# Experts' rows stored by token and choice and added on VectorE, instead of accumulated in memory by the DMA

## The chip, the cores and the metric

The kernel runs on one core of a Trainium2 chip. The metric is the device time of one execution in microseconds (us), the median of several runs. The names of the engines in the profile: PE is TensorE (matmuls; PEld its weight loads), DVE is VectorE, ACT is ScalarE, POOL is GpSimd, SP is SyncE, which here only issues DMAs. A name with q (SPq, PEq) is the sequencer of the engine.

## What is computed

One step of a two-layer network on 384 tokens (128 of a prompt, 256 of a sample), 1024 channels wide. Each layer has a mixer part (a recurrence, window attention, pooling, neighbourhood attention, merged by gates) and then a mixture of experts, the part that matters here:

```
scores = sigmoid(tok @ w_router);  idx = top_k(scores + b_router, 4)
gate   = 2.5 * scores[idx] / sum(scores[idx])
routed = sum over the 4 chosen experts e: ((silu(tok @ w_eg[e]) * (tok @ w_eu[e])) * gate) @ w_ed[e]
shared = (silu(tok @ w_sg) * (tok @ w_su)) @ w_sd
x      = x + g2 * (routed + shared)
```

There are 32 experts with 256 hidden channels each; an expert's weights are 3 MB (2 MB up, 1 MB down), all in 32-bit floats. So 1536 rows (384 tokens, 4 choices) of 4 KB go out of the experts per layer.

## The kernel before

**Units and pairs.** Experts work on units of 64 rows (HB). Two units are a pair, and there are 19 pairs (`NPAIR`), 38 static units (`NSTAT`); the seven experts with the most tokens get a whole pair each, and 24 get one unit. The remaining one and what does not fit goes into late rounds, a loop whose count is known at run time, entered at unit 18; in this data it runs once per layer. A table on the chip gives, for each slot of each unit, the token (`row_index`), the place where its output goes (`sum_index`) and the gate (`unit_gate`). Slots without a token have an index out of range, and the indirect DMA leaves them out.

**The loop, unit by unit.** POOL gathers the token rows of a pair from memory (`gather`, line 679). TensorE transposes them (`turned`), multiplies with the up weights (`up`, line 839 waits for its bank, and the lines ahead of the call for the weights), ScalarE takes the silu, VectorE multiplies with the gate (`weighted`, line 2121), TensorE transposes (`hidden`) and multiplies with the down weights (`down`). VectorE copies the product into `Y[u % 2]` (`unit_rows`, line 2127; 128 partitions: 64 rows in two halves of 512 channels). POOL then issues an indirect DMA that adds these half rows to a sum in memory (`add`, line 689): `sum_d[0]` for even units, `sum_d[1]` for odd ones and for the last two that go this way. An index occurs once within a DMA; between DMAs on one sum `added` waits until the one before has landed. The last pair (units 36 and 37) does not go to memory: its rows are put into the result by a product with a one-hot matrix (`last_hot`, `Ylast`).

**Weights.** SP loads them in the order in which TensorE uses them, four slots of 2 MB for up weights (line 561), four of 1 MB for down weights (line 646). A load waits until TensorE has freed its slot; the same four large slots later take the weights of the modulation (`mods`: `TAIL_MODS` and `NORM_MODS`, two blocks of 2 MB each, at the end of layer 0 for layer 1) and of the input projection (`w_in`).

**End of a layer.** SP fetches the first sum as three tiles of 128 tokens x 1024 channels (`sums_back`, line 567) when the even units are done, in layer 0 between `TAIL_MODS` and `NORM_MODS`; ScalarE fetches the second (line 1601) when all are done. VectorE adds the first (line 2178), in layer 0 then evacuates the modulation blocks, adds the second tile by tile (line 2185) and signals each to TensorE, which transposes the result onto the last pair's product. VectorE adds it to `xT` (line 1971), and the next layer's norm begins, or the output is stored.

**Zeroing.** Both sums are zeroed by ScalarE's DMAs (line 1391) at the start of each layer, ahead of the evacuation of the projections.

**Tables.** `unit_indices` (lines 2139 to 2143) turns the product of one-hot matrices into the index tables and signals POOL; the entries come from three multiplications (line 2103).

## Time and profile before

| | us |
|---|---|
| median of 3 runs (lowest, highest) | 1715.04 (1708.27, 1716.25) |
| the profiled execution's own time | 1716.38 |
| its span, first to last instruction | 1714.2 |
| PE busy | 1556.8 (91%) |
| DVE busy | 546.2 (32%) |
| ACT busy | 393.2 (23%) |
| POOL busy | 217.9 (13%) |

The DMA engines moved 385.9 MB, 225 GB/s over the span. The table's shares are averages over stages of very different kinds: expert loops lie at about 560 to 850 us (layer 0) and 1404 to 1700 us (layer 1), the mixers before them. A busy share or a DMA share slightly over 1 comes from packets that overlap.

### The profile page before, as it was taken

Reading aid. Unit: us, or ns where it says so; the run is one execution under the profiler, and the core shown is the slowest. Engines: PE = TensorE matmul, PEld = TensorE weight load, DVE = VectorE, ACT = ScalarE, POOL = GpSimd, SP = SyncE. Lnnn points to the kernel's source line nnn. Section 1 sums busy time; section 2 is a strip of 40 time slices with the busy share of each in tenths; the row PEclk is TensorE's granted clock in tenths of the full one; section 3 lists DMA queues with packets and bytes.
Section 4 is the critical chain, followed back from the end, with each engine's and each line's share of the span. In section 5 each row is a group of like instructions: output and inputs, shape, how many; then the busy total and the mean of one; then the engine's idle time right before and its main releaser. Section 6 shows DMA issues by size and latency. Waiting matters only on the chain. (4 is left out here: it accounts for less than half of the span.)

```text
span 1714.2 us, 27417 instructions
## 1 busy us (share of the span) xinstructions
PE 1556.8 (91%) x9656; PEld 959.3 (56%) x9656; DVE 546.2 (32%) x1359; ACT 393.2 (23%) x855; POOL 217.9 (13%) x178
## 2 busy tenths in 40 slices
PE   4999989999999988888779999899999898888897
PEld 3665656655555555455446656566555555555454
DVE  3056654311135111111161557543111531111114
ACT  3143325500121111111122332453001311111110
POOL 0003200000001232232100032000000013232320
PEclk8999999999999999999979999999999999999999
DMA  9713345542437999999983024416144199999994
GB/s 357 261 61 99 63 147 179 182 144 99 146 123 304 333 384 382 359 376 394 366 298 136 26 98 102 135 72 209 50 147 158 47 365 361 389 369 354 382 381 164
DMA packets 167093, 385.90 MB, mean 225 GB/s; under 512 B 21036, under 2 KB 58924, under 8 KB 166576
## 3 DMA queue, kind: packets, MB, share of 16 engines
q1 hardware_dynamic: 143456, 340.28, 53.7%
q0 software_dynamic: 16992, 24.96, 6.0%
q10 hardware_dynamic: 6512, 18.90, 3.0%
q8 instruction: 81, 1.33, 0.3%
q14 instruction: 52, 0.43, 0.1%
HBM read 375.42 MB, written 31.98 MB: 238 GB/s over the span
## 5 line engine op out<-in xcount | busy, mean ns | idle before, releaser
L788 PE MATMUL ab<-hT,slot 128*128 128x384 f32 x1344 | 452.4, 492 | 10.3 <-PEq L816 6.8
L788 PEld LDWEIGHTS ab<-hT,slot 128*128 128x128 f32 x1344 | 255.9, 192 | 187.9 <-issue 20.1
L788 PE MATMUL vb<-slot,arena 128*64 128x256 f32 x2560 | 303.3, 391 | 61.9 <-PEq L839 61.8
L788 PEld LDWEIGHTS vb<-slot,arena 128*64 128x64 f32 x2560 | 203.2, 140 | 144.9 <-issue 80.7
L689 POOL DMA_INDIRECT expert_sums<-arena,sum_index x72 | 112.9, 1568 | 360.7 <-POOLq L688 189.1
L2121 DVE SCALAR_TENSOR_TENSOR arena<-vb,unit_gate,arena 128x128 f32<-128x128 f32 x80 | 28.1, 351 | 377.3 <-DVEq L2120 377.3
L788 PE MATMUL ab<-slot,hT 128*128 128x384 f32 (+1 forms) x384 | 118.1, 463 | 0.0
L788 PE MATMUL vb<-nat,arena 128*64 128x512 f32 (+2 forms) x464 | 111.1, 537 | 1.8 <-PEq L951 1.2
L822 PEld LDWEIGHTS ab<-con,arena 128*128 128x128 f32 x532 | 60.3, 145 | 77.9 <-issue 76.7
L1417 ACT ACTIVATE con<-ab,sm 128x384 f32<-128x384 f32 x64 | 37.3, 583 | 288.4 <-ACTq L1324 288.2
L788 PE MATMUL vb<-yT,slot 128*128 128x384 f32 x288 | 103.2, 487 | 0.0
L788 PEld LDWEIGHTS ab<-slot,hT 128*128 128x128 f32 x384 | 71.6, 190 | 41.9 <-issue 4.6
L1537 ACT ACTIVATE arena<-vb 128x128 f32<-128x128 f32 x80 | 22.2, 278 | 312.6 <-ACTq L1536 312.6
L822 PE MATMUL ab<-con,arena 128*128 128x128 f32 x532 | 84.1, 289 | 9.5 <-PEq L797 9.5
L1853 DVE TENSOR_TENSOR con<-vb,con 128x384 f32<-128x384 f32 x48 | 26.8, 559 | 206.6 <-DVEq L1621 206.2
L2127 DVE COPY arena<-vb 128x512 f32<-128x512 f32 x80 | 55.4, 692 | 113.4 <-DVEq L2126 113.4
L788 PE MATMUL vb<-arena 64*32 64x128 f32 (+4 forms) x920 | 77.1, 360 | 12.0 <-PEq L1071 7.7
L788 PE MATMUL vb<-merged,slot 128*128 128x384 f32 x256 | 83.0, 487 | 1.1 <-PEq L797 1.1
L733 POOL TENSOR_TENSOR arena<-arena 128x256 f32<-128x256 f32 x2 | 2.1, 1050 | 635.0 <-POOLq L732 635.0
L1544 ACT ACTIVATE arena<-ab 128x512 f32<-128x512 f32 x80 | 47.3, 597 | 151.2 <-ACTq L1324 151.2
L788 PEld LDWEIGHTS vb<-yT,slot 128*128 128x128 f32 x288 | 54.6, 190 | 37.9
L788 PE MATMUL vb<-slot,scT 128*32 128x128 f32 x1536 | 49.3, 285 | 21.3 <-PEq L797 21.3
(268 smaller groups left out, 1444.8 us busy)
## 6 DMA issues: line engine op xcount, KB each, us to landing
slot<-in_w_up SPq DMA_DIRECT2D x64, 2048.0 KB
slot<-in_w_mod SPq DMA_DIRECT2D x24, 2048.0 KB
slot<-in_w_mgate SPq DMA_DIRECT2D x32, 1024.0 KB
nat<-in_w_down SPq DMA_DIRECT2D x32, 1024.0 KB, 17.6
slot<-in_w_in SPq DMA_DIRECT2D x10, 2048.0 KB
arena<-in_w_down SPq DMA_DIRECT2D x16, 1024.0 KB, 18.9
hT<-in_w_down SPq DMA_DIRECT2D x16, 1024.0 KB, 20.6
slot<-in_w_out SPq DMA_DIRECT2D x4, 2048.0 KB
```

What stands on the lines that cost most here:

```text
L689: pool.indirect_dma_start(sum_d[b if to is None else to], bass.IndirectOffsetOnAxis(ap=index.bitcast(U32), axis=0), Y[b], None, bounds_che ...
L733: nc.gpsimd.tensor_tensor(a_shared[0], si_shared[0], ups_pair, ALU.mult)
L788: i = nc.tensor.matmul(out, lhsT, rhs, start=start, stop=stop, skip_group_check=True)
L822: last = nc.tensor.transpose(bank[:, P * k:P * k + P], x, ident)
L1417: empty(lambda o: f(gb[u % 2], o[:, 0:T], ACT.Sigmoid, bias=s_("bmg")[:, col:col + 1]))
L1537: return f(si[b], vb[b][:, 0:P], ACT.Silu)
L1544: empty(lambda o: f(XT[b][:, 4 * g:4 * g + 4, :], o[:, :].rearrange("p (a b) -> p a b", b=P), ACT.Copy))
L1853: empty(lambda o: vec.tensor_tensor(g, o[:, 0:T], g, ALU.mult))
L2121: vec.scalar_tensor_tensor(aa[b], vb[b][:, P:2 * P], g, si[b], ALU.mult, ALU.mult)\
L2127: vec.tensor_copy(dst, vb[2 + b][:, :]).then_inc(vfree[2 + b], 1)
```

## The change

The experts' outputs are no longer added in memory. Memory has a place for each token and choice (four blocks of 512 rows of 4 KB, 384 used), so that each output row is written once, by a plain indirect store; the index now holds choice x 512 + token. The late rounds store too. The last two units ahead of the last pair (34 and 35) still accumulate, in a third buffer of their own. At the end SP fetches twelve tiles (three per choice) and three late ones, all on its own queue, and VectorE adds them: choice 0 between unit 36's and unit 37's weighting, choice 1 ahead of the copies of the last pair's rows, choice 2 behind them, then the late tiles, then choice 3, whose additions TensorE waits for. Tiles share six buffers, so choices 2 and 3 are fetched when choices 0 and 1 have been added. In layer 0 the first six tiles now stand ahead of `TAIL_MODS` on SP's queue, the rest between `TAIL_MODS` and `NORM_MODS`. The zeroing (all four choices and the late buffer) moves behind the projections. TensorE's program is the same.

```diff
-FAR = 4096
+CSTRIDE = 512
+FAR = TOPK * CSTRIDE + CSTRIDE - 1
...
+        choice_d = nc.dram_tensor("choice_rows", [TOPK * CSTRIDE * 2, D // 2], F32, kind="Internal").ap()
+        late_d = nc.dram_tensor("late_sums", [T * 2, D // 2], F32, kind="Internal").ap()
+        choice_rows = choice_d.rearrange("(k r h) n -> k r (h n)", k=TOPK, h=2)
+        late_sums = late_d.rearrange("(r h) n -> r (h n)", h=2)
...
-        acc_second = merged_flat.rearrange("p (t n) -> p t n", n=D)
-        acc_now = [sum_d[b].rearrange("(k t p) n -> t p k n", k=2, p=P) for b in range(2)]
+        tiles = [XG[(NPAIR - 5 + t) % DEEP] for t in range(NT)] + [merged_flat[:, D * t:D * t + D] for t in range(NT)]
+        late_tiles = [XG[(NPAIR - 1) % DEEP]] + [XT[q % 2].rearrange("p a b -> p (a b)") for q in (NPAIR - 2, NPAIR - 1)]
...
-            def sums_back():
-
-                sp.wait_ge(routed_done[0], 1).then_inc(routed_done[0], -1)
+            def choice_tiles(first, last):
+
+                if first == 0:
+                    sp.wait_ge(choices_stored, 1).then_inc(choices_stored, -1)
+                for i in range(first, last):
+                    b = i % (2 * NT)
+                    if i >= 2 * NT:
+                        sp.wait_ge(tile_read, 1).then_inc(tile_read, -1)
+                    sp.dma_start(tiles[b], choice_rows[i // NT, P * (i % NT):P * (i % NT) + P, :]).then_inc(tile_in[b], 16)
+
+            def late_tiles_back():
+
+                sp.wait_ge(late_sums_done, 1).then_inc(late_sums_done, -1)
                 for t in range(NT):
-                    sp.dma_start(acc_first[t].rearrange("p (k n) -> p k n", k=2), acc_now[0][t]).then_inc(first_acc_in, 16)
+                    if t == NT - 1:
+                        sp.wait_ge(last_up_read, 1).then_inc(last_up_read, -1)
+                    sp.dma_start(late_tiles[t], late_sums[P * t:P * t + P, :]).then_inc(late_tiles_in, 16)
+
+            def rest_of_sums():
+                choice_tiles(2 * NT, 3 * NT)
+                late_tiles_back()
+                choice_tiles(3 * NT, TOPK * NT)
...
+                    choice_tiles(0, 2 * NT)
                     mods(TAIL_MODS)
-                    sums_back()
+                    rest_of_sums()
                     mods(NORM_MODS)
...
-            sums_back()
+            choice_tiles(0, 2 * NT)
+            rest_of_sums()
...
-            def add(index, b, out, to=None):
+            def store(index, b, out):
 
                 pool.wait_ge(yj_ready, 1).then_inc(yj_ready, -1)
-                pool.indirect_dma_start(sum_d[b if to is None else to], bass.IndirectOffsetOnAxis(ap=index.bitcast(U32), axis=0), Y[b], None,
+                pool.indirect_dma_start(choice_d, bass.IndirectOffsetOnAxis(ap=index.bitcast(U32), axis=0), Y[b], None,
+                                        bounds_check=TOPK * CSTRIDE * 2 - 1, oob_is_err=False).then_inc(out, 16)
+
+            def add_late(index, b, out):
+
+                pool.wait_ge(yj_ready, 1).then_inc(yj_ready, -1)
+                pool.indirect_dma_start(late_d, bass.IndirectOffsetOnAxis(ap=index.bitcast(U32), axis=0), Y[b], None,
                                         bounds_check=2 * T - 1, oob_is_err=False, compute_op=ALU.add).then_inc(out, 16)
...
-                                add(sum_now[:, b:b + 1], b, late_sums_out)
+                                store(sum_now[:, b:b + 1], b, late_sums_out)
...
                     if u >= NSTAT - 4:
                         added(u - 1)
-                    add(sum_index[:, u:u + 1], u % 2, sums_out[u % 2], 1 if u >= NSTAT - 4 else None)
+                        if u == NSTAT - 4:
+                            pool.sem_inc(choices_stored, 1)
+                        add_late(late_index[:, u - NSTAT + 4:u - NSTAT + 5], u % 2, sums_out[u % 2])
+                    else:
+                        store(sum_index[:, u:u + 1], u % 2, sums_out[u % 2])
...
-                    if u == NSTAT - 5:
-                        pool.sem_inc(routed_done[0], 1)
...
                 added(NSTAT - 3)
-                pool.sem_inc(routed_done[1], 1)
+                pool.sem_inc(late_sums_done, 1)
...
-                for b in range(2):
-                    act.dma_start(sum_d[b], A["zeros"]).then_inc(sums_zeroed, 16)
-
...
                 tell(proj_done)
+                act.dma_start(choice_rows.rearrange("k r n -> r k n")[0:T], A["zeros"].rearrange("r (k n) -> r k n", k=TOPK))\
+                    .then_inc(sums_zeroed, 16)
+                act.dma_start(late_sums, A["zeros"][:, 0:D]).then_inc(sums_zeroed, 16)
                 warm(ACT.Sqrt)
...
-                act.wait_ge(routed_done[1], 1).then_inc(routed_done[1], -1)
-                for t in range(NT):
-                    act.dma_start(acc_second[:, t, :].rearrange("p (k n) -> p k n", k=2), acc_now[1][t])\
-                        .then_inc(acc_in[t], 16)
...
-                for t in range(NT):
-                    k = slice(TOPK * t, TOPK * t + TOPK)
-                    vec.tensor_scalar(unit_token[:, k, :], unit_hot[:, k, :], c_("token")[:, t:t + 1], None, ALU.mult)
+                vec.tensor_tensor(unit_token, unit_hot, c_("choice").unsqueeze(2).to_broadcast([P, n, NUX]), ALU.mult)
...
-                        vec.tensor_scalar(row_index[q, :], o[q, k:NUX:2], float(FAR), None, ALU.add)
-                        vec.tensor_scalar(sum_index[q, :], o[q, 0:NUX], float(FAR + T * k), None, ALU.add)
+                        vec.tensor_scalar(sum_index[q, :], o[q, 0:NUX], FAR + 0.5 * k, 2.0, ALU.add, ALU.mult)
+                    settle()
+                    for k in range(2):
+                        q = slice(HB * k, HB * k + HB)
+                        vec.tensor_scalar(row_index[q, :], sum_index[q, k:NUX:2], 1, CSTRIDE - 1, ALU.logical_shift_right, ALU.bitwise_and)
                     dve.drain().then_inc(table_ready, 1)
+                    vec.tensor_scalar(late_index[:, :], sum_index[:, NSTAT - 4:NSTAT - 2], 2 * CSTRIDE - 1, None, ALU.bitwise_and)
...
+                def add_tiles(k):
+                    for t in range(NT):
+                        b = NT * (k % 2) + t
+                        dve.wait_ge(tile_in[b], 16).then_inc(tile_in[b], -16)
+                        last = vec.tensor_tensor(acc[:, t, :], acc[:, t, :], tiles[b], ALU.add)
+                        if k < 2:
+                            last.then_inc(tile_read, 1)
+                        if k == TOPK - 1:
+                            tell(acc_added)
+                    settle()
...
+                    if u == NSTAT - 2:
+                        add_tiles(0)
+                dve.sem_inc(last_up_read, 1)
                 v.restart()
                 vec.tensor_copy(last_token, row_index[:, NPAIR - 1:NPAIR])
                 settle()
                 for t in range(T // HB):
                     vec.tensor_scalar(last_hot[:, HB * t:HB * t + HB], c_("jobs")[:, 0:HB], last_token, -float(HB * t),
                                       ALU.subtract, ALU.is_equal)
+                add_tiles(1)
                 for k in range(2):
                     out_rows(k, Ylast[:, k, :])
                 tell(last_rows_ready)
-                dve.wait_ge(first_acc_in, 16 * NT).then_inc(first_acc_in, -16 * NT)
-                for t in range(NT):
-                    vec.tensor_tensor(acc[:, t, :], acc[:, t, :], acc_first[t], ALU.add)
-                settle()
+                add_tiles(2)
                 if l == 0:
                     for m in TAIL_MODS:
                         modulated(*m)
+                dve.wait_ge(late_tiles_in, 16 * NT).then_inc(late_tiles_in, -16 * NT)
                 for t in range(NT):
-                    dve.wait_ge(acc_in[t], 16).then_inc(acc_in[t], -16)
-                    vec.tensor_tensor(acc[:, t, :], acc[:, t, :], acc_second[:, t, :], ALU.add)
-                    tell(acc_added)
+                    vec.tensor_tensor(acc[:, t, :], acc[:, t, :], late_tiles[t], ALU.add)
+                settle()
+                add_tiles(3)
...
+    put("choice", (i[:, None, None] + P * np.arange(NT)[None, :, None] + CSTRIDE * np.arange(TOPK)[None, None] - FAR).reshape(P, -1))
...
-    h["zeros"] = np.zeros((2 * T, D // 2), np.float32)
+    h["zeros"] = np.zeros((T, TOPK * D), np.float32)
```

## Rows read from the trace of the kernel before

**Rows 1.** Busy time in two stretches: us, PE, PEld, DVE, ACT, POOL, clock, DMA share, GB/s

```profile
614.00:707.00 93.00, 76.71 (x536) 45.08 (x532) 12.51 (x24) 13.18 (x36) 25.18 (x21) 0.96 1.03 384
1459.00:1555.00 96.00, 80.82 (x556) 48.30 (x552) 13.21 (x25) 13.40 (x37) 27.15 (x21) 0.95 1.03 375
```

**Rows 2.** Timeline of PE: start, us, engine, line, form, count, [idle before]; first the rhythm

```profile
572.80 3.67 PE L788 MATMUL vb<-slot,arena 128*64 128x256 f32 x32 [1.10 <-PEq L839]
...
641.59 5.36 PE L788 MATMUL vb<-slot,arena 128*64 128x256 f32 x32 [3.57 <-PEq L839]
...
679.35 5.29 PE L788 MATMUL vb<-slot,arena 128*64 128x256 f32 x32 [2.35 <-PEq L839]
...
776.39 3.67 PE L788 MATMUL vb<-slot,arena 128*64 128x256 f32 x32 [2.96 <-PEq L839]
...
1484.60 5.36 PE L788 MATMUL vb<-slot,arena 128*64 128x256 f32 x32 [3.54 <-PEq L839]
...
1514.35 5.36 PE L788 MATMUL vb<-slot,arena 128*64 128x256 f32 x32 [2.76 <-PEq L839]
...
1621.80 5.11 PE L788 MATMUL vb<-slot,arena 128*64 128x256 f32 x32 [3.27 <-PEq L839]
```

**Rows 3.** DMA queues, 560 to 830 us, layer 0's expert loop

```profile
DMA packets 30451, 100.37 MB, mean 372 GB/s; under 512 B 4485, under 2 KB 4485, under 8 KB 30427
...
q1 hardware_dynamic: 22939, 89.92, 84.1%
...
q0 software_dynamic: 7488, 10.13, 16.5%
```

**Rows 4.** The software queue, 797 to 823 us: four accumulates, no gather

```profile
q0 software_dynamic: 555, 0.50, 10.9%
```

**Rows 5.** DMA, 547 to 560 us: five gathers, no accumulate; last the us to landing

```profile
DMA packets 1477, 5.10 MB, mean 392 GB/s; under 512 B 234, under 2 KB 234, under 8 KB 1476
...
q0 software_dynamic: 720, 2.12, 41.4%
...
arena<-h_rows,row_index POOLq DMA_INDIRECT x3, 7.7
```

**Rows 6.** End of layer 0: timelines of SP, POOL, DVE, PE; second an issue's landing

```profile
822.93 0.38 SPq L646 DMA_DIRECT2D nat<-in_w_down  x1
...
nat<-in_w_down SPq DMA_DIRECT2D x1, 1024.0 KB, 15.7
...
823.14 1.55 POOL L689 DMA_INDIRECT expert_sums<-arena,sum_index  x1 [5.65 <-POOLq L688]
...
857.34 3.50 DVE L2178 TENSOR_TENSOR yT<-yT,arena 128x1024 f32<-128x1024 f32 x3 [9.09 <-DVEq L2176]
...
865.06 1.23 DVE L2185 TENSOR_TENSOR yT<-yT,merged 128x1024 f32<-128x1024 f32 x1 [0.23 <-DVEq L2184]
...
889.58 9.72 PE L788 MATMUL ab<-hT,slot 128*128 128x384 f32 x24 [1.96 <-PEq L816]
```

**Rows 7.** End of layer 1: timelines of POOL and DVE

```profile
1669.95 1.55 POOL L689 DMA_INDIRECT expert_sums<-arena,sum_index  x1 [5.62 <-POOLq L688]
...
1694.84 3.50 DVE L2178 TENSOR_TENSOR yT<-yT,arena 128x1024 f32<-128x1024 f32 x3 [0.25 <-DVEq L2176]
...
1701.44 1.23 DVE L2185 TENSOR_TENSOR yT<-yT,merged 128x1024 f32<-128x1024 f32 x1 [0.23 <-DVEq L2184]
```

**Rows 8.** ACT behind the projections; ScalarE's queue, 885 to 935 us, both zeroings

```profile
187.99 0.84 ACT L1452 ACTIVATE arena<-arena 128x768 f32<-128x768 f32 x1 [7.24 <-ACTq L1451]
...
q10 hardware_dynamic: 96, 3.15, 15.8%
```

**Rows 9.** The first gather and the first transposes of gathered rows

```profile
543.76 1.20 POOL L679 DMA_INDIRECT arena<-h_rows,row_index  x1 [7.99 <-POOLq L678]
...
555.98 1.04 PE L822 MATMUL ab<-con,arena 128*128 128x128 f32 x8
```

More of the change, by code:

```diff
@@ L54 @@
                ("first", 2 * T), ("nmask", HD), ("wmask", 2 * T), ("cos", 2 * HD), ("sin", 2 * HD),
-               ("inv", 2 * PADU), ("before", P), ("jobs", 80), ("token", NT), ("unit", NE)):
+               ("inv", 2 * PADU), ("before", P), ("jobs", 80), ("token", NT), ("unit", NE), ("choice", NT * TOPK)):
     CN[_n] = (_at, _at + _w)
@@ L314, in build @@
         sum_index = ib("sum_index", [P, NUX], I32)
+        late_index = ib("late_index", [P, 2], I32)
         job_expert = ib("job_expert", [1, NE + 1 + EXTRA], I32)
@@ L319, in build @@
         h2_d = nc.dram_tensor("h2_rows", [T, D], F32, kind="Internal").ap()
-        sum_d = [nc.dram_tensor(f"expert_sums{b}", [2 * T, D // 2], F32, kind="Internal").ap() for b in range(2)]
+        choice_d = nc.dram_tensor("choice_rows", [TOPK * CSTRIDE * 2, D // 2], F32, kind="Internal").ap()
+        late_d = nc.dram_tensor("late_sums", [T * 2, D // 2], F32, kind="Internal").ap()
+        choice_rows = choice_d.rearrange("(k r h) n -> k r (h n)", k=TOPK, h=2)
+        late_sums = late_d.rearrange("(r h) n -> r (h n)", h=2)
         arena = sb("arena", [P, 11520])
@@ L412, in build @@
         last_token = small[:, 60:61]
-        acc_first = [XG[(NPAIR - 5 + t) % DEEP] for t in range(NT)]
         vb = [ctx.enter_context(nc.psum_tensor(f"vb{i}", [P, 512], F32)) for i in range(NBANK)]
@@ L495, in build @@
         at_ready = sem("at_ready")
-        acc_ready = sem("acc_ready")
         chosen_ready = sem("chosen_ready")
@@ L523, in build @@
         yj_free = [sem(f"job_output_free{i}") for i in range(2)]
-        routed_done = [sem(f"first_sums_complete_{e}") for e in ("sp", "act")]
+        choices_stored, late_sums_done = sem("choice_rows_stored"), sem("late_sums_complete")
+        last_up_read = sem("last_pair_read_by_its_up_products")
         last_rows_ready = sem("rows_of_the_last_pair_ready")
-        first_acc_in = sem("first_sums_of_tokens_in")
-        acc_in = [sem(f"sums_of_tokens_in{t}") for t in range(NT)]
+        tile_in = [sem(f"choice_tile_in{i}") for i in range(2 * NT)]
+        tile_read = sem("choice_tile_read")
+        late_tiles_in = sem("late_tiles_in")
         y_ready = sem("y_ready")
```

## The prediction, made before any run of the changed kernel

> **What bounds the kernel now.** I read the stretches of the two expert loops first. In the stretch shown of each loop the DMA engines are busy all the time (share 1.03) at 375 to 384 GB/s, while TensorE is busy 76.7 of 93 us in layer 0 and 80.8 of 96 us in layer 1 [rows 1]. So I asked what TensorE waits for. Its own rhythm has a small gap: ahead of every even unit's up product 1.10 us go by, and the 32 products take 3.67 us. Six long gaps stand out (all shown), and behind five of them the products are longer too, by 1.4 to 1.7 us: the engine comes back at a lower rate [rows 2]. Against the rhythm (the unit at 679 us is an odd one, which has no gap otherwise) they cost 4.2, 4.0 and 1.9 us in layer 0 and 4.1, 3.3 and 3.6 us in layer 1: 21 us, and with a few smaller ones, which I put at 4 us, about 25 us. The same wait stands for loaded weights; since the queue is full there, I read these as weights that come late. They are all that a lighter DMA load can give back inside the loops. Elsewhere the loops run in TensorE's order and no DMA saving shows.
>
> Then the ends of the layers. In layer 0 VectorE waits 9.09 us for the first three sum tiles, until 857.34; its last addition ends at 866.3 [rows 6]. The queue is behind there. In layer 1 nothing is late: the additions run back to back from 1694.84, the last ends at 1702.7 [rows 7], and VectorE's own work is the chain.
>
> **Part 1, the accumulate becomes a store (line 689).** POOL issues the same number of indirect DMAs, so only their DMA time changes. In one loop the software queue took 16.5% of 270 us = 44.6 us for 10.13 MB, the weights 84.1% = 227 us for 89.92 MB, 2.53 us per MB. At the weights' price 10.13 MB are 25.6 us: 19 us too many per layer [rows 3]. Gathers alone (five of them) took 41.4% of 13 us = 5.4 us for 2.12 MB, 2.5 us per MB [rows 5]; four accumulates without a gather took 10.9% of 26 us = 2.8 us for 0.50 MB, 5.7 us per MB [rows 4]. So the excess is the accumulates'. Part of it stays, because rows whose index is out of range still send packets. From the gathers: 16 engines x 5.38 us = 86 us of packet time, 486 large packets at the weights' 158 ns (227 us x 16 / 22939) make 77 us, the rest over 234 small packets is about 40 ns each [rows 3, 5]. 4485 small packets x 40 ns / 16 = 11 us remain; 8 us per layer go, 0.22 us for each of 36 accumulates. Bounds: 0 (a store may cost what the accumulate did; writing to many more places could even cost a little, I allow 3 us) and 19 us.
>
> The Trainium skill ("Collectives: The Full Stack", Part 3's account of why ReduceScatter is half of AllGather) says that an add in the DMA path needs two source reads and measured 1.93 times the copy's cost. By that page the excess would be 0.93 of the payload's time, an estimate of 14 us a layer; the trace's 5.7 against 2.5 us per MB does not contradict it, since it holds the small packets too. This would make the faster rival likelier; no term below uses it.
>
> What 8 us bring: a saving counts only where the queue is full. An accumulate comes every 6.6 us (half of a pair's 13.2), and the queue is full up to the stalls at 614 to 707 and 762 to 776 us in layer 0, likewise in layer 1: some 17 accumulates per layer, so about 4 us per layer come back: **-8 us**. Six or seven more shorten the queue ahead of layer 0's end by 1.5 us, used below. Bounds for the loops: +3 to -25.
>
> **Part 2, the end of layer 0.** Removed: six tiles of 0.52 MB. Added: twelve tiles and three late ones, 7.9 MB, all on SP's queue. At 2.53 us per MB a tile is 1.33 us, a modulation block (2.1 MB) 5.3 us [rows 3].
> SP now waits for the store of unit 33 (issued 823.14, about 8 us to land as now) before the two modulation loads. What is queued behind this wait are those loads; it costs nothing itself, because the down weights issued at 822.93 land only 15.7 us later, at 838.6: the queue has work until then [rows 6]. From 838.6 in queue order: tiles 0 to 2 at 842.6, 3 to 5 at 846.6; less 1.5 us for the lighter queue 845.1; two modulation blocks 855.7; between them ScalarE's parameter loads of layer 1 (0.9 MB, 2.3 us) and the two late accumulates (1 us): 859; tiles 6 to 8 at 863, late tiles 867, tiles 9 to 11 at 871. VectorE: the three late additions 867 to 870.5 (three take 3.50), a drain, then three of 1.46 with their signals: 875.1 against 866.3 [rows 6]: **+8.8 us**. Also late, but inside this: choice 0's additions stand ahead of unit 37's weighting, which is held from 840 to about 843. TensorE's two modulation products wait for their later loads, and need not be done before 863. Behind the tiles follow the norm's two modulation blocks and the first input weights: 871 + 3 x 5.3 = 887, where TensorE asks for those weights at 889.58 today [rows 6], 898 after: covered by 11 us; without that every us would count. Bounds: +3.5 (only VectorE's extra additions after the last rows) to +16.
>
> **Part 3, the end of layer 1.** No weights compete. Unit 33's store is issued at 1669.95, so tiles 0 to 2 come at about 1681 to 1684. VectorE adds them between unit 35's copy and unit 37's weighting, in a gap that it spends waiting today. Choice 1's additions fall into the wait for the last products. After the last rows there were two rounds of three (3.5 and 4.4 us, 1694.84 to 1702.7); now there are three (choice 2, late, choice 3: 3.5 + 3.5 + 4.4) [rows 7]: with the extra drain **+3.9 us**. Its tiles have been asked for by then. TensorE idles 3 us more ahead of the transposes and may come back at half rate, as it does behind the stalls of [rows 2]: **+1 us**, bounds 0 to 2. For the whole end: +3.5 to +8, the upper end with the tiles some 3 us late.
>
> **Part 4, the zeroing.** 3.15 MB per layer move from the start of the layer to the end of the projections and become 7.86 MB. The old place cost nothing on TensorE's path. At the new one the DMA engines are idle. 3.15 MB took 15.8% of 50 us = 7.9 us of engine time, so 7.86 MB take about 20 us [rows 8]; POOL needs the zeros only some 350 us later. ScalarE issues them, and its next work that counts is the square at 187.99 after 7.24 us of waiting [rows 8]. If the queue accepts the descriptors in that time it costs 0, which I take: weights wait 15.7 us in SP's queue [rows 6], which is some 6 MB accepted ahead. Upper bound: ScalarE is held until all is moved, 20 less 9 us = 11 us per layer.
> The Trainium skill ("DMA: Bandwidth & Descriptors", Latency and other measured facts) gives falling rates where streams step through HBM by large powers of two (164 GB/s at 2 MiB). The choices here lie 2 MiB apart. By that page the zeroing would take an estimated 48 us instead of 20 and the hold would be likelier; no run shows it yet.
>
> **Part 5, the tables.** Three multiplications become one, and the index tables get two dependent steps and a drain: the tables are ready about 0.4 us later. The first gather is issued at 543.76 and lands 7.7 us later, at 551.5; TensorE turns its rows at 555.98 [rows 5, 9]. 4 us of cover: 0.
>
> **Sum.** -8 + 8.8 + 3.9 + 1 = +5.7 us. The profiled execution took 1716.4 us and would take 1722; the median of the runs is 1715.0, so I forecast 1720.7.
>
> **Rivals.**
> - Relief is worth more (0.18): the accumulates cost most of the 19 us, so nearly all 25 us of stalls go, and layer 0's queue is 3 us shorter still: -25 + 8.8 - 3 + 4.9 = -14, 1701. For it: five times a stall brings 1.5 us of slow products that go with it. Against: full stretches hold only two thirds of the accumulates.
> - No relief (0.20), the other side: a scattered 2 KB store costs what the accumulate cost, the loops stay as they are, and only the longer ends are left: +8.8 + 1.5 + 4.9 = +15, 1730. It decides as soon as the software queue's share stays at 16%. For it: packets per DMA are few, and many are small.
> - ScalarE held by the zeroing (0.12): its place is the square behind the projections in both layers; from 9 us of holding on each us is lost. Half of the bound, 5.5 us per layer: +5.7 + 11 = +17, 1732. Against: SP's queue takes some 6 MB ahead.
> - My forecast 0.50.
>
> **How the numbers follow.** 0.5%, about what a measurement of this kernel can tell from no change, is 8.6 us: 1706.5 to 1723.6. The forecast's case lies in it and spreads to both sides by a few us; I count it as same. The first rival is faster, the other two slower: 0.18, 0.50, 0.32. The range takes in most of each rival: 1703 to 1735.
>
> **What would show it.** Loops: the software queue's share falls from 16.5% to about 13.5% of the same stretch and half of the long gaps shrink. End of layer 0: from the issue of the last down weights to the end of the last addition 52 us where it was 43.4 [rows 6]. End of layer 1: from unit 33's issue to there 36.7 us where it was 32.8 [rows 7]. ScalarE's square still follows on its input. I am wrong if the gaps vanish altogether, if they stay, or if ScalarE shows a hole behind the projections.

## The result and the profile after

The changed kernel takes 1698.8 us (median of 4 runs), the kernel before 1715.6 us beside it (4 runs, the three of the table above and one more): a ratio of 0.9912, 95% interval 0.9885 to 0.9939. It is faster by about 0.9%; the forecast was 1720.7 us in a range of 1703 to 1735, so it is wrong in sign and the time lies outside the range. In the profiled executions the span went from 1714.2 to 1696.8 us, 17.4 us less.

Where they went, in us, from the two traces (the loops from unit 0's to unit 37's weighting on DVE, the ends from there to the last addition of a tile, all read from the timelines of DVE; so are the loop and end times below; differences are of unrounded times):

| stretch | before | after | difference |
|---|---|---|---|
| start to unit 0 of layer 0 | 564.6 | 565.3 | +0.7 |
| expert loop, layer 0 | 275.4 | 262.1 | -13.2 |
| end of layer 0 | 26.3 | 31.9 | +5.6 |
| to unit 0 of layer 1 | 541.6 | 542.0 | +0.4 |
| expert loop, layer 1 | 278.4 | 263.0 | -15.5 |
| end of layer 1 | 16.3 | 20.6 | +4.3 |
| last addition to the end | 11.5 | 11.8 | +0.3 |

**The loops.** First the busy times in full stretches of both loops, columns as in [rows 1]:

```profile
614.00:707.00 93.00, 81.25 (x606) 48.57 (x603) 13.55 (x26) 14.33 (x39) 21.04 (x25) 1.00 1.03 409
1453.00:1549.00 96.00, 83.71 (x618) 49.45 (x616) 14.59 (x28) 15.49 (x42) 21.00 (x24) 1.00 1.02 405
```

TensorE is busy 81.3 of 93 us where it was 76.7, the clock is at 1.00 where it was 0.96, and the DMA engines move 405 to 409 GB/s where it was 375 to 384. Their share is the same 1.02 to 1.03 as before: this column alone doesn't tell whether weights come late. The waits of PE at the up products over the whole span, after and then before (total us, times, longest):

```profile
PE vb L820 <- PEq L871: 42.0, 38, 1.4
```

```profile
PE vb L788 <- PEq L839: 61.8, 44, 3.6
```

The longest is 1.4 us where it was 3.6: every long gap of [rows 2] is gone, in both layers, and the steps from unit to unit follow TensorE's rhythm (6.03 and 7.17 us, a few 0.2 to 0.3 more), but for the late round and the last pair. The waits fell by 19.8 us; the slow products behind five of the gaps took another 8.1 us [rows 2]. Together that is 27.9 of the 28.7 us that the loops gained.

That the gaps were late weights, as the prediction read them, is an elimination, since the traces hold no landing time of an up weight. Ahead of the gap that ends at 641.59 the bank was free at 636.53 (end of VectorE's weighting) and ScalarE's copy of the gathered rows was done at 638.65; ahead of all six gaps these two were ready 1.7 to 2.9 us before the product. Of what the product waits for, only its weights are left.

The DMA queues in layer 0's loop, which answer to [rows 3], and the median time to landing:

```profile
DMA packets 28486, 101.91 MB, mean 389 GB/s; under 512 B 3651, under 2 KB 3651, under 8 KB 28462
...
q1 hardware_dynamic: 23278, 91.46, 88.5%
...
q0 software_dynamic: 5184, 10.12, 10.3%
...
nat<-in_w_down SPq DMA_DIRECT2D x15, 1024.0 KB, 11.0
...
choice_rows<-arena,sum_index POOLq DMA_INDIRECT x34, 6.5
```

The software queue (POOL's, q0) took 10.3% of 262 us = 27.0 us where it was 44.6 us, for the same 10.12 MB, and sent 5184 packets where it was 7488. That is 17.6 us less; the forecast had 8. In layer 1's loop it is 28.2 us where it was 45.7 (10.7% of 264 us, 16.2% of 282), 17.5 less. A down weight lands 11.0 us after its issue, before it was 17.7.

**The end of layer 0,** SP, DVE and PE, answering to [rows 6]:

```profile
817.74 1.30 SPq L576 DMA_DIRECT2D arena<-choice_rows  x3
...
821.00 4.00 SPq L566 DMA_DIRECT2D slot<-in_w_mod  x2
...
825.10 10.77 SPq L576 DMA_DIRECT2D arena<-choice_rows  x3
...
835.97 2.19 SPq L584 DMA_DIRECT2D arena<-late_sums  x3
...
821.51 0.35 DVE L2147 SCALAR_TENSOR_TENSOR arena<-vb,unit_gate,arena 128x128 f32<-128x128 f32 x1 [5.17 <-DVEq L2146]
...
823.76 3.50 DVE L2190 TENSOR_TENSOR yT<-yT,arena 128x1024 f32<-128x1024 f32 x3 [0.25 <-DVEq L2189]
...
827.47 0.35 DVE L2147 SCALAR_TENSOR_TENSOR arena<-vb,unit_gate,arena 128x128 f32<-128x128 f32 x1 [0.21 <-DVEq L2146]
...
845.08 3.79 DVE L2190 TENSOR_TENSOR yT<-yT,arena 128x1024 f32<-128x1024 f32 x3 [9.39 <-DVEq L2189]
...
851.56 3.50 DVE L2227 TENSOR_TENSOR yT<-yT,arena 128x1024 f32<-128x1024 f32 x3 [1.37 <-DVEq L2225]
...
858.15 1.23 DVE L2190 TENSOR_TENSOR yT<-yT,merged 128x1024 f32<-128x1024 f32 x1 [0.23 <-DVEq L2189]
...
880.81 19.67 PE L820 MATMUL ab<-hT,slot 128*128 128x384 f32 x55 [2.01 <-PEq L848]
```

Tiles 6 to 8 are what VectorE waits 9.39 us for, until 845.08, the late ones 1.37 us more; the last addition ends at 859.4. From the issue of the last down weights (810.99) to there it is 48.4 us, before 43.4; the forecast said 52. TensorE comes to the input weights 53.3 us behind unit 37's weighting (880.81 - 827.47), before 49.6 (889.58 - 839.97).

**The end of layer 1,** DVE and PE, answering to [rows 7]:

```profile
1656.81 0.35 DVE L2147 SCALAR_TENSOR_TENSOR arena<-vb,unit_gate,arena 128x128 f32<-128x128 f32 x1 [5.17 <-DVEq L2146]
...
1660.33 3.80 DVE L2190 TENSOR_TENSOR yT<-yT,arena 128x1024 f32<-128x1024 f32 x3 [1.52 <-DVEq L2189]
...
1664.35 0.35 DVE L2147 SCALAR_TENSOR_TENSOR arena<-vb,unit_gate,arena 128x128 f32<-128x128 f32 x1 [0.21 <-DVEq L2146]
...
1672.78 3.50 DVE L2190 TENSOR_TENSOR yT<-yT,arena 128x1024 f32<-128x1024 f32 x3 [0.25 <-DVEq L2189]
...
1677.17 3.50 DVE L2227 TENSOR_TENSOR yT<-yT,arena 128x1024 f32<-128x1024 f32 x3 [0.90 <-DVEq L2225]
...
1683.76 1.22 DVE L2190 TENSOR_TENSOR yT<-yT,merged 128x1024 f32<-128x1024 f32 x1 [0.23 <-DVEq L2189]
...
1666.38 1.08 PE L820 MATMUL vb<-hT,arena 128*64 128x512 f32 x1 [1.04 <-PEq L1320]
...
1682.26 0.46 PE L820 MATMUL vb<-con,yT 128*128 128x128 f32 x2 [3.98 <-PEq L1344]
```

Three rounds behind the last rows, as forecast, with a wait of 0.90 us for the late tiles. What was not forecast: VectorE waits 1.52 us for choice 0's tiles with unit 37's weighting behind them, so that it comes 7.54 us behind unit 36's (5.96 in layer 0). The last pair's products start at the slow pace of 1.08 us, where the first took 0.61 before; but before it was the later ones that were slow, and all 16 take 5.3 us in both traces, at a mean granted clock of 0.72 (1666 to 1672 us, before 1688 to 1694). From unit 33's issue (1646.52) to the last addition it is 38.5 us, before 32.8; the forecast said 36.7.

**The zeroing,** ACT behind the projections of layer 0 and two landings of its queue, to be read beside [rows 8]:

```profile
177.48 3.97 ACTq L1480 DMA_DIRECT2D late_sums<-in_zeros  x1
...
182.04 1.28 ACT L1365 ACT_TABLE_LOAD   x1 [5.35 <-issue]
...
186.00 0.84 ACT L1484 ACTIVATE arena<-arena 128x768 f32<-128x768 f32 x1 [2.47 <-ACTq L1483]
...
choice_rows<-in_zeros ACTq DMA_DIRECT2D x1, 6144.0 KB, 27.9
...
out_fin<-yT ACTq DMA_DIRECT2D x1, 128.0 KB, 22.0
```

The issue of the second zeroing holds ScalarE's queue for 3.97 us, and the table load comes after an idle 5.35 us; the square at 186.00 still has 2.47 us to wait for its input. The choices' zeros (6.3 MB) take 27.9 us to land, and ScalarE's small store behind them 22.0 us, before 6.6. Beside it there is something that the forecast didn't look for: TensorE idles 1.85 us ahead of its pooling product at 186.08, and the profile names no releaser. Experiment 5 comes back to it.

### The profile page after: what moved, and what is told of

The parts are those of the page before. It is cut to its first block and busy times, and to the rows that moved or that the text cites. A ratio compares the mean times of both kernels' runs of the same rounds, so it can differ in the third digit from the quotient of the medians.

```text
span 1696.8 us, 27495 instructions
## 1 busy us (share of the span) xinstructions
PE 1549.8 (91%) x9656; PEld 956.0 (56%) x9656; DVE 565.9 (33%) x1375; ACT 393.1 (23%) x855; POOL 176.8 (10%) x178
## 5 line engine op out<-in xcount | busy, mean ns | idle before, releaser
L820 PE MATMUL vb<-slot,arena 128*64 128x256 f32 x2560 | 293.5, 382 | 42.0 <-PEq L871 42.0
L820 PEld LDWEIGHTS vb<-slot,arena 128*64 128x64 f32 x2560 | 195.4, 137 | 122.9 <-issue 58.6
L713 POOL DMA_INDIRECT choice_rows<-arena,sum_index x68 | 67.8, 996 | 350.8 <-POOLq L702 163.4
```

The source lines that it names most:

```text
L713: pool.indirect_dma_start(choice_d, bass.IndirectOffsetOnAxis(ap=index.bitcast(U32), axis=0), Y[b], None, bounds_check=TOPK * CSTRIDE * 2 ...
L820: i = nc.tensor.matmul(out, lhsT, rhs, start=start, stop=stop, skip_group_check=True)
```

## Experiments

All ratios are against the kernel before, run beside each kernel.

**1. The accumulate put back into the changed kernel.**

```diff
-  bounds_check=TOPK * CSTRIDE * 2 - 1, oob_is_err=False).then_inc(out, 16)
+  bounds_check=TOPK * CSTRIDE * 2 - 1, oob_is_err=False, compute_op=ALU.add).then_inc(out, 16)
```

> The changed kernel with its 36 stores per layer (late rounds included) turned back into accumulates at the same places; everything else as changed. Theory A (the accumulate's DMA time held up the weights in the loops, and the store freed it): the long gaps come back, the loops take 25 to 29 us more together, so 1724 to 1729 us; the software queue's share of layer 0's loop goes from 10.5% back to about 16.5%. Rival B (the gain came from the moved zeroing or another part): at most 5 us slower than 1698.8.

Measured: 1734.2 us, 1.0123 (1.0082 to 1.0164). Software queue and a down weight's landing in layer 0's loop, PE's waits at the up products, and VectorE's wait for choice 0's tiles ahead of unit 37's weighting in layer 1:

```profile
q0 software_dynamic: 7488, 10.13, 16.1%
...
nat<-in_w_down SPq DMA_DIRECT2D x15, 1024.0 KB, 17.2
...
PE vb L820 <- PEq L871: 60.9, 43, 3.3
...
1695.23 3.75 DVE L2190 TENSOR_TENSOR yT<-yT,arena 128x1024 f32<-128x1024 f32 x3 [5.40 <-DVEq L2189]
```

The loops take 279.0 and 283.8 us, 37.7 more than with the store, the queue's share is back at 16.1% of 275 us = 44.3 us, and the longest wait at 3.3 us. The theory that the gain is the store's holds; the time is some 5 us above its expectation. Not all of the 37.7 us is gaps: with the heavier queue choice 0's tiles come later and hold unit 37's weighting, which comes 8.30 and 11.37 us behind unit 36's where it was 5.96 and 7.54. That makes 6.2 us, about what the expectation left out. With the accumulate the change would be a loss of 1.2%: its other parts cost that.

**2. The store alone in the kernel before.**

```diff
-  bounds_check=2 * T - 1, oob_is_err=False, compute_op=ALU.add).then_inc(out, 16)
+  bounds_check=2 * T - 1, oob_is_err=False, **(dict(compute_op=ALU.add) if to is not None else {})).then_inc(out, 16)
```

> The kernel before with a plain store in place of the accumulate for units 0 to 33 and the late rounds, into the same two buffers (so rows of one token overwrite each other there and the sum is left out); the ends of the layers as before. Theory A: both loops lose their gaps, 28 us, and the old short ends stay: 1686 to 1689 us, some 11 us faster than the changed kernel. Rival B: 1711 to 1718 us. If the rows' new places matter (the stores of one token in four places), it lies between.

Measured: 1675.8 us, 0.979 (0.9752 to 0.9828). Software queue in layer 0's loop and PE's waits:

```profile
q0 software_dynamic: 5184, 10.12, 10.3%
...
PE vb L789 <- PEq L840: 42.2, 38, 1.4
```

The loops take 261.9 and 261.0 us, 31 us less than before, and the longest wait is 1.4 us. The rows' new places have no part in it: the same 5184 packets and 10.3% of 261 us = 26.9 us for stores that overwrite each other in two small buffers. It is 37 us faster, 9 more than expected. The ends are shorter as well: 22.4 us in layer 0 (before 26.3), where a lighter queue lets the same tiles in earlier, and 14.6 us in layer 1 (before 16.3). The latter is TensorE's: the last pair's 16 products take 3.7 us at a granted clock of 1.00 (1646 to 1652 us), where they took 5.3 us at 0.72 in both other traces. So the bill of the new ends is larger than before against after shows: 9.5 and 6.0 us against the ends of this kernel, the 6.0 with 1.7 us of slow products in it. Its layer 1 computes on other values and other choices of experts, so the second loop's and mixer's last 2 to 3 us are not to be read closely.

**3. Half of the accumulates.**

```diff
+  how = dict(compute_op=ALU.add) if b == 1 else {}
   pool.indirect_dma_start(choice_d, ...)
-  bounds_check=TOPK * CSTRIDE * 2 - 1, oob_is_err=False).then_inc(out, 16)
+  bounds_check=TOPK * CSTRIDE * 2 - 1, oob_is_err=False, **how).then_inc(out, 16)
```

> The changed kernel with the odd units' stores as accumulates. It asks how the gain depends on the DMA time freed. If the gap time is proportional to the DMA work: half of the 28 us, so 1712 to 1714 us. If the queue only has to stay under a threshold, nearly none comes back: 1699 to 1704 us. If gaps appear with the first accumulates: 1720 and more.

Measured: 1709.8 us, 0.9977 (0.9958 to 0.9996). The same rows:

```profile
q0 software_dynamic: 6336, 10.13, 12.4%
...
nat<-in_w_down SPq DMA_DIRECT2D x15, 1024.0 KB, 13.6
...
PE vb L821 <- PEq L872: 45.1, 40, 1.8
```

The queue's time is 12.4% of 266 us = 33.0 us, a little over a third of the way back from 27.0 to 44.3. The loops take 266.7 and 269.8 us: 4.6 and 6.9 us over the store's, of the 16.9 and 20.8 that all accumulates cost, 27% and 33%. Between no accumulates and half of them the loops lose 11.5 us, between half and all 26. In all that is 31% of the loss at 35% of the queue's time (6 of 17 us), and the total lies between the first two expectations. But 4.3 of the 11.5 us are unit 37's hold (7.98 and 9.82 us behind unit 36's), as 6.2 of the 37.7 were. Without it the loops lose 7.2 of 31.5 us, 23%, and the waits at the up products grow by 3.1 of 18.9 us, 16%. So the gaps begin below full load, but grow less than the queue's time at first and faster later; one point between the ends tells no more. The profiled execution was the fastest of ten, 1704.6 us, and so may show too little loss.

**4. Left-out rows only, as stores and as accumulates.** Every row of units 0 to 33 is left out of the sum by the bound. The diff is that of the stores; the second kernel has `compute_op=ALU.add` in the same call besides.

```diff
-  bounds_check=TOPK * CSTRIDE * 2 - 1, oob_is_err=False).then_inc(out, 16)
+  bounds_check=0, oob_is_err=False).then_inc(out, 16)
```

> The changed kernel with a bound that leaves out every row of the stores (the experts' outputs of units 0 to 33 are left out of the sum): the indirect DMAs are all issued, but send only what a left-out row sends. It prices the left-out rows. If 40 ns for each small packet, as the prediction had it, holds for a store: the software queue's time in layer 0's loop falls from 27 us to 11 us for gathers plus some 14 us for stores. If left-out rows are nearly free in a store: to about 15 us. The time stays within 5 us of the changed kernel, as its loops have no gap to lose.

> The same with accumulates in place of stores, every row left out. If the accumulate's excess lies in the rows that are written (read, add, write): no excess here, the software queue's share and the time as in the run beside it. If it lies in the descriptors of any row, left out or not: some 10 to 17 us more queue time per loop than with stores, and part of the gaps.

Measured: 1695.3 us and 1695.1 us, 0.990 each. The software queue in layer 0's loop (560 to 822 us; packets, MB, share) and an issue on POOL, first with stores:

```profile
q0 software_dynamic: 5184, 4.20, 4.9%
...
778.14 0.99 POOL L713 DMA_INDIRECT choice_rows<-arena,sum_index  x1 [5.02 <-POOLq L712]
```

with accumulates:

```profile
q0 software_dynamic: 7488, 4.22, 5.4%
...
777.49 1.55 POOL L713 DMA_INDIRECT choice_rows<-arena,sum_index  x1 [4.45 <-POOLq L712]
```

The gathers and the left-out rows take 4.9% of 262 us = 12.8 us as stores, 5.4% = 14.1 us as accumulates. An accumulate sends 64 packets more than a store whatever its rows (7488 - 5184 over 36 of them), and these cost 1.3 us per loop. The written rows then cost 27.0 - 12.8 = 14.2 us as stores and 44.6 - 14.1 = 30.5 us as accumulates, for 5.9 MB: 2.4 and 5.2 us per MB, a ratio of 2.15. 16 of the 17.6 us are in the rows that are written. A short stretch without gathers says the same. The four stores of 785 to 811 us in the changed kernel are to be read beside [rows 4]:

```profile
q0 software_dynamic: 320, 0.52, 5.3%
```

That is 1.4 us for 0.52 MB where four accumulates took 2.8 us for 0.50. With every row left out, four stores take 0.8% of 26 us = 0.2 us and four accumulates 1.4% = 0.4 us (786 to 812 us): 10 ns for each of their 320 and 576 packets, and 1.9 us for 36 stores.

Where the excess comes from within the written rows, the packets hint at. The store dropped 2304 packets per loop, but those under 512 B fell only from 4485 to 3651, by 834. The other 1470 belonged to written rows, one for each 4 KB of the 5.9 MB. So the store sends a row of 4 KB as one packet, the accumulate as two of 2 KB. By an estimate from the sums above a packet of a written row takes 30.5 us x 16 / 2900 = 168 ns in the accumulate and 14.2 us x 16 / 1450 = 157 ns in the store, near a weight's 158 ns. So the excess goes with twice the packets at about the same price each. Whether it is their number or an additional read behind each, these runs don't separate; a store that sends 2 KB packets would, and wasn't run.

Of the expectations, the near-free case holds for the stores (12.8 us where it had 15), and the excess isn't in the left-out rows (1.3 us, not 10 to 17).

The accumulate also takes 1.55 us on POOL where the store takes 0.99; as the second kernel has no long gap (loops of 262.4 and 261.4 us), that issue time is not what cost the gaps.

The Trainium skill's two source reads and 1.93 times the copy's cost ("Collectives: The Full Stack", Part 3's account of ReduceScatter) were weighed ahead of the run and left out of the sum. The page's ratio is a little below the 2.15 measured here. That it is the second read is what these runs don't show: the queue's bytes are the same 10.12 and 10.13 MB, and the packets are twice as many.

**5. The zeroing at its old place.**

```diff
+  act.dma_start(choice_rows.rearrange("k r n -> r k n")[0:T], ...)
+  act.dma_start(late_sums, A["zeros"][:, 0:D]).then_inc(sums_zeroed, 16)
   for dst, fn in ((qT, ACT.Copy), (sig[0], ACT.Sigmoid), (sig[1], ACT.Sigmoid)):
...
   tell(proj_done)
-  act.dma_start(choice_rows.rearrange("k r n -> r k n")[0:T], ...)
-  act.dma_start(late_sums, A["zeros"][:, 0:D]).then_inc(sums_zeroed, 16)
```

> The changed kernel with its zeroing (7.9 MB) at the old place, ahead of the evacuation of the projections. If the new place costs ScalarE about 1 us per layer by the held issue (3.97 us in the trace of after) and the old one cost nothing: 1696 to 1698 us. If 7.9 MB at the layer's start delay the input weights: 1702 to 1715 us.

Measured: 1694.6 us, 0.9896 (0.986 to 0.9933), against 0.9912 for the changed kernel: the intervals overlap. By the ratios it is 2.7 us less for both layers together; a second pair, below, differs by 1.6 us in the same sense (1696.0 and 1694.4). Longer stretches of the mixers don't settle it: in the second pair's traces the square is followed by the first sorting of scores after 328.9 us with the new place and 326.3 with the old, but two traces of the same changed kernel give 328.6 and 326.5. In layer 1 it is 465.6 and 463.3 us from the first input product to the sorting, and 469.7 and 467.0 in the two traces of one kernel.

What does separate the two is the gap on TensorE in layer 0 ahead of the pooling product. It is there in all seven traces with the new place, 1.00 to 1.85 us long, and in none of the seven with the old place, the kernel before among them. The DMA engines are full with the zeros at that time: a share of 1.01 to 1.04 from 180 to 188 us in the changed kernel, at most 0.06 in the seven others. ScalarE's step behind the square comes 3.88 and 3.05 us after it in the two traces of the changed kernel, 2.78 in this one. Layer 1 has no such gap. So the new place costs TensorE 1 to 2 us in layer 0; a cost in layer 1 isn't shown. Why TensorE waits isn't shown either: the profile names no releaser, POOL's work for this product had ended at 161 us, and that the zeros hold up something that TensorE needs from memory is a guess. The expectation had the right size, 1696 to 1698 us being 1 to 3 us less, but from ScalarE's held issue alone.

**6. The changed kernel again, and a shorter end.** First the changed kernel as it is.

> The changed kernel once more, unaltered, as the base for the three beside it and to see how far its stretches repeat: 0.989 to 0.994 of the kernel before; both loops 262 to 263 us from unit 0's to unit 37's weighting; the mixers within 3 us of the first trace.

Measured: 1697.8 us, 0.9911 (0.9891 to 0.993), loops of 262.2 and 263.4 us; the mixers are 2.6 and 1.3 us shorter than in the first trace. Next, TensorE adds the late tiles and choice 3's while it transposes, in place of VectorE:

```diff
-  for t in range(NT): ... mm(bank[:, P * t:P * t + P], acc[:, t, P * c:P * c + P], ident, ...)
+  for s in range(3):
+      for t in range(NT):
+          x = (acc[:, t, :], late_tiles[t], tiles[NT + t])[s]
+          mm(bank[:, P * t:P * t + P], x[:, P * c:P * c + P], ident, False, s == 2 and t == NT - 1)
...
-  for t in range(NT):
-      vec.tensor_tensor(acc[:, t, :], acc[:, t, :], late_tiles[t], ALU.add)
-  settle()
-  add_tiles(3)
```

> The changed kernel with the last two rounds of additions taken from VectorE: TensorE transposes the late tiles and choice 3's tiles itself and accumulates them onto the last pair's product, beside the sum of the rest. It tells whether the longer ends (5.6 and 4.3 us in the trace) are VectorE's chain or the tiles' arrival. If VectorE's chain: layer 1's end 4 to 6 us shorter, layer 0's 2 to 4 us, in all 6 to 9 us, so 1690 to 1693 us. If the tiles come late in both layers: 0 to 2 us.

Measured: 1696.0 us, 0.989 (0.9867 to 0.9912), 1.8 us less, within the intervals. End of layer 1, PE and one row of DVE behind it:

```profile
1676.86 0.83 PE L820 MATMUL vb<-con,arena 128*128 128x128 f32 x6
...
1677.53 0.83 PE L820 MATMUL vb<-con,merged 128*128 128x128 f32 x6
...
1678.20 0.83 PE L820 MATMUL vb<-con,yT 128*128 128x128 f32 x6
...
1682.54 0.35 DVE L2005 SCALAR_TENSOR_TENSOR xT<-vb,mT,xT 128x128 f32<-128x128 f32 x1 [1.27 <-DVEq L1655]
```

VectorE's chain was shortened, but TensorE pays 0.67 us for each source of each bank, 2.0 us per bank for three, and VectorE now waits 1.27 us for each bank, where it was 0.54 us at most from bank to bank. The bound moved from VectorE to TensorE. In layer 0 the way from unit 37's weighting to the input products shrank from 53.9 to 52.1 us; in layer 1 the way to the end of the span grew from 32.3 to 34.9 us. So the 1.8 us fit the expectation's second number, but not for its reason, tiles that come late.

The same with the zeroing at its old place:

> The same, and the zeroing at its old place at the start of the layer. If the new place costs (ScalarE held 4 us at the issue, the small loads behind it delayed): 2 to 4 us less than the kernel beside it without this. If not: within 1 us of it.

Measured: 1694.4 us, 0.9887 (0.9865 to 0.9908), read under 5. Then, besides, the first tail modulation's weights loaded ahead of the tiles:

```diff
+  mods(TAIL_MODS[:1])
   choice_tiles(0, 2 * NT)
-  mods(TAIL_MODS)
+  mods(TAIL_MODS[1:])
```

> The same, and in layer 0 the first of the two modulation loads ahead of the choice tiles on SP's queue, so that it fills the time in which SP waits for the stores (the DMA rate dips to about 150 to 240 GB/s there). If that dip costs: 1 to 3 us less than without. If choice 0's tiles then come too late for unit 37's weighting: 1 to 4 us more.

Measured: 1691.7 us, 0.9877 (0.9855 to 0.99), not to be told from the kernel without it. Unit 37's weighting comes 10.58 us behind unit 36's in layer 0, 4.6 over the rhythm, and yet from unit 0 to the input products of layer 1 it takes 312.8 us where it was 313.7: both expected effects are there and nearly cancel.

**7. One source on TensorE.** Only choice 3's tiles are transposed and accumulated by TensorE, ahead of the sum in each bank; VectorE keeps the late additions. The zeroing is at its old place.

```diff
-  x = (acc[:, t, :], late_tiles[t], tiles[NT + t])[s]
+  x = (tiles[NT + t], acc[:, t, :])[s]
```

> The changed kernel with zeroing at the old place and only choice 3's tiles transposed and accumulated by TensorE, ahead of the sum's transposes of each bank; VectorE keeps the late additions and signals each. A bank then costs TensorE 1.3 us (6 transposes) where all nine cost 2.0, about VectorE's own pace of 1.0 to 1.3 us. Expected 3 to 4 us less per layer end than the changed kernel, so 0.983 to 0.986 of the kernel before. If the end is bound elsewhere (TensorE's transposes at half rate): 0.987 to 0.989.

Measured: 1687.1 us, 0.985 (0.9826 to 0.9874), faster than the kernel before and, beyond either interval, than the changed one (0.9891 to 0.993). The place of the zeroing is a part of that: against the changed kernel with only this part (0.9896) or with nine transposes as well (0.9887) the intervals still touch, and it is the traces that show the difference. PE at the end of layer 0, and a row of DVE in layer 1:

```profile
852.85 0.83 PE L820 MATMUL vb<-con,yT 128*128 128x128 f32 x6
...
853.52 0.83 PE L820 MATMUL vb<-con,merged 128*128 128x128 f32 x6
...
873.59 3.00 PE L820 MATMUL ab<-hT,slot 128*128 128x384 f32 x6 [2.02 <-PEq L848]
...
1676.68 0.35 DVE L2003 SCALAR_TENSOR_TENSOR xT<-vb,mT,xT 128x128 f32<-128x128 f32 x1 [0.60 <-DVEq L1653]
```

A bank takes 1.34 us, close to VectorE's pace, which waits 0.60 us per bank. From unit 37's weighting to the input products it is 49.0 us (53.9 in the changed kernel, 51.6 with nine transposes and the zeroing early); in layer 1, to the end of the span, 31.3 us (32.3 and 35.1). The ratio is the expected one, its parts aren't: 3 to 4 us were expected at each end, 4.9 and 1.0 came.

And with the modulation's weights first, as above:

> The same, and the first of the two modulation loads ahead of the choice tiles in layer 0: 1 us less than without, as with nine transposes; equal if unit 37's held weighting (4.6 us there) takes it back.

Measured: 1687.1 us, 0.9854 (0.9829 to 0.9878): no difference to the kernel without it. Unit 37's weighting is held again (10.08 us behind unit 36's).

## Why the prediction was wrong

**The reading of the bound was right.** It named the long gaps as late weights, 25 us of them in both loops, and the ends of the layers as the other side. The gaps are what went, and the ends what was added. Which of the two is larger was got wrong: the forecast had -8 against +13.7, the trace -28.7 against +9.9.

**The failed step is Part 1, "8 us per layer go".** It took 11 of the 19 us of excess for small packets that stay, from a price of 40 ns that was the small difference of two large numbers (86 less 77 us in [rows 5]). The runs with every row left out show about 10 ns: all 36 stores made of nothing else take about 2 us, the rest of the 12.8 us being 4.20 MB of gathers at the 2.54 us per MB of [rows 5], 10.7 us. Measured: 17.6 us of the queue's time per loop go, close to the upper bound of 19 that the prediction had; of its 11 us that stay, 1.4 us did. Few of the small packets left with the accumulate (4485 became 3651): they had hardly cost anything. The excess was in the packets of the written rows.

**The second step, "about 4 us per layer come back",** was the first one's size passed on, and two things more. 17 accumulates at 0.49 us each (17.6 / 36) are 8.3 us per layer; what came back was 13.2 and 15.5. The products that TensorE runs at its lower rate behind a gap make 3.3 us of it in layer 0 and 4.8 in layer 1 [rows 2], and vanish with the gap; this was noted under the first rival and left out of the sum. That leaves 9.9 and 10.7 beside 8.3. The 4.0 us that are left stay open: savings outside the full stretches may count as well, which no run here separates.

**Part 2, the end of layer 0, +8.8,** came out as +5.6; the order of what is late was right (tiles 6 to 8, then the late ones, then the chain of additions). The term was too large mainly since the queue was lighter than the 1.5 us assumed: experiment 2 shows the old end 3.9 us shorter by the store alone, and with 3.9 for 1.5 the forecast's own chain gives +6.4. Against that end the tiles cost 9.5 us.

**Part 3, the end of layer 1, +3.9 and +1,** measured +4.3 from unit 37's weighting to the last addition and +0.3 behind it. The chain was right; the 1 us for TensorE's slow return isn't seen. Not foreseen was the hold of unit 37's weighting by 1.5 us (it lies inside the loop's figure); the prediction had this hold for layer 0 alone, where the trace shows none. By the sign that the prediction named, from unit 33's issue, the end grew by 5.7 us.

**Part 4, the zeroing, 0.** The rival of a held ScalarE was there in small: 4 us held, 2.5 us of slack left. What is lost is on TensorE, 1 to 2 us in layer 0 (experiment 5), and its reason is open. ScalarE's queue took 65.3% of 39 us (176 to 215) = 25.5 us for 8.00 MB, nearly all of it zeros:

```profile
q10 hardware_dynamic: 2096, 8.00, 65.3%
```

That is 3.2 us per MB, above the 2.5 of the old zeroing. For rows 2 MiB apart the Trainium skill ("DMA: Bandwidth & Descriptors", Latency and other measured facts) has falling rates. The measured time lies between the 20 us of the old rate and the 48 us estimated by the page, with other traffic beside the zeros in the latter part, so the full effect doesn't show here.

**Part 5, the tables, 0.** Nothing of it shows: unit 0's weighting comes 50.6 us behind the sorting of layer 1 in the one trace and 50.9 in the other, and 52.0 when the changed kernel was run again.

**The sum again with the measured terms:** -28.7 + 5.6 + 4.3 + 1.4 (mixers and the last stretch) = -17.4 us. It is the rival "relief is worth more" (0.18, -14 us), by its mechanism and nearly by its number.

## What to carry to other kernels

In these loops, whose DMA engines were busy all the time, a DMA that adds in memory cost its queue more than twice a plain store of the same rows. Most of that time came back from TensorE: 28.7 us of loops for some 35 us of queue, the slow products behind the gaps included. Half of the accumulates cost less than half of it, so the last ones on a full queue are the dear ones. When the excess of one kind of DMA over the bytes' price is clear in the trace, take the whole of it as the likely saving unless a direct row shows that some stays; a per-packet price from the difference of two near sums is no such row. Additions that move from memory to the end of a layer can be split between the engines that are idle there: here one source on TensorE was worth more than three.

## What the runs showed of the hardware

- An accumulating indirect DMA of 128 rows of 2 KB sends 64 packets more than a store, takes 1.55 us on POOL instead of 0.99, and its written rows take 5.2 us of queue time per MB instead of 2.4. By the counts the store puts two such rows into one packet of 4 KB where they lie next to each other.
- Rows left out by the bound are nearly free: 36 DMAs made of nothing else cost about 2 us, some 10 ns per packet.
- A lighter load quickens more than its own share: with 17.6 us less of 262 the median landing of a down weight fell from 17.7 to 11.0 us, while the DMA share stayed at 1.02 to 1.03.
- A DRAM-to-DRAM zeroing of 7.9 MB in rows of 4 KB held the issuing queue of ScalarE for 4 us, and a 128 KB store behind it landed after 22.0 us instead of 6.6. While it ran, TensorE stood still for 1.0 to 1.85 us in layer 0 with no releaser named.
